# A hybrid layer on one core: row tiles of x prepared one by one, with the value projection between them

**Profiler page.** The page is one execution under the profiler, slowest core; times in us unless marked ns, Lnnn a source line. Parts: engine busy times, 40 slices in busy tenths (PEclk is TensorE's granted clock), DMA queues, the critical chain, the costliest instruction groups (busy, mean ns, idle before and its releaser), DMA issues.

```text
span 700.9 us, 9815 instructions
## 1 busy us (share of the span) xinstructions
PE 574.4 (82%) x3556; PEld 318.8 (45%) x3557; DVE 207.1 (30%) x480; ACT 185.5 (26%) x367; POOL 57.5 (8%) x153
## 2 busy tenths in 40 slices
PE   1699999999999969998996267989997859977800
PEld 1344444454446546556644254545544525544400
DVE  2210021667752263545244730110110010100025
ACT  5100145312331553343122031221221111211114
POOL 1000000000000110311221320000000000000045
PEclk9899999999999978998997579999999999999965
DMA  8933113031200073000057643999999999999763
GB/s 328 409 132 120 59 62 120 5 117 32 92 1 1 30 289 132 1 1 30 32 238 274 241 146 136 357 420 418 419 419 420 420 419 418 420 421 420 290 213 161
DMA packets 39287, 151.80 MB, mean 217 GB/s; under 512 B 3536, under 2 KB 3664, under 8 KB 30544
## 3 DMA queue, kind: packets, MB, share of 16 engines
q1 hardware_dynamic: 30768, 129.51, 46.2%
q10 hardware_dynamic: 6176, 13.37, 5.1%
q0 software_dynamic: 2304, 8.39, 3.6%
HBM read 133.70 MB, written 17.56 MB: 216 GB/s over the span
## 4 chain that ended last, share of the span: by engine, by line
PE 63%; DMA 13%; SPq 8%; DVE 6%; issue 4%; ACT 3%; POOL 1%; DVEq 1%; POOLq 0%; ACTq 0%
PE bank L568 16%; PE bank L786 12%; PE bank L570 10%; PE bank L725 8%; DMA arena<-in_w 7%; PE bank L800 5%; SPq L432 3%; DMA arena<-in_w_in 3%; SPq L433 3%; PE bank L698 2%; ACT arena L843 2%; PE bank L684 2%; DMA arena<-h_rows,idx 2%; SPq L436 1%; PE bank L742 1%
## 5 line engine op out<-in xcount | busy, mean ns | idle before, releaser
L843 ACT ACTIVATE arena<-bank 128x512 f32<-128x512 f32 (+3 forms) x180 | 82.8, 463 | 403.8 <-PE bank L786 106.5
L786 PE MATMUL bank<-arena 128*64 128x256 f32 x1120 | 141.3, 409 | 29.0 <-issue 16.8
L786 PEld LDWEIGHTS bank<-arena 128*64 128x64 f32 x1120 | 89.3, 147 | 74.3 <-issue 38.2
L568 PE MATMUL bank<-arena 128*128 128x512 f32 x256 | 114.3, 607 | 5.6 <-DMA arena<-in_w_in 5.6
L843 ACT ACTIVATE arena<-arena 128x1024 f32<-128x1024 f32 (+8 forms) x107 | 80.2, 762 | 102.8 <-DVE arena L1216 28.8
L570 PE MATMUL bank<-arena 128*128 128x512 f32 x192 | 85.6, 597 | 0.0
L568 PEld LDWEIGHTS bank<-arena 128*128 128x128 f32 x256 | 49.3, 194 | 66.7 <-issue 66.5
L800 PE MATMUL bank<-arena 128*64 128x512 f32 x280 | 66.6, 593 | 6.1 <-issue 2.4
L725 PE MATMUL bank<-arena 128*128 128x512 f32 x128 | 62.6, 617 | 1.3 <-issue 1.0
L1366 DVE TENSOR_TENSOR arena<-arena,bank 128x128 f32<-128x128 f32 x35 | 10.0, 287 | 170.2 <-ACT arena L843 170.2
L570 PEld LDWEIGHTS bank<-arena 128*128 128x128 f32 x192 | 35.4, 190 | 40.6 <-issue 40.0
(11 more groups left out here) (171 smaller groups left out, 410.3 us busy)
## 6 DMA issues: line engine op xcount, KB each, us to landing
arena<-in_w SPq DMA_DIRECT2D x96, 1024.0 KB, 23.4
arena<-in_w_in SPq DMA_DIRECT2D x7, 2048.0 KB, 20.2
expert_rows<-arena ACTq DMA_DIRECT2D x70, 128.0 KB, 6.3
expert_rows<-arena ACTq DMA_DIRECT2D x4, 1024.0 KB, 13.4
arena<-in_w_out SPq DMA_DIRECT2D x2, 2048.0 KB, 8.4
arena<-in_x SPq DMA_DIRECT2D x4, 512.0 KB, 5.2
arena<-in_rel_ext SPq DMA_DIRECT2D x1, 2048.0 KB, 9.4
h_rows<-arena SPq DMA_DIRECT2D x4, 512.0 KB, 2.8
```

The lines of the kernel that those rows point to most:

```text
L568: last = pe.matmul(ps[:], w[:, k, j * P:(j + 1) * P], hT[:, k, :], start=k == 0, stop=k == KD - 1)
L786: last = pe.matmul(ps[m * WIN:(m + 1) * WIN, 0:FF], xw[:, k, :], w13[:, m, k, :], start=k == 0, stop=k == KD - 1)
L843: return act.activation(out_, in_, f, **k)
```

**Starting point.**

| what | before |
|---|---|
| time, median of 3 runs | 701.02 us (700.18 to 706.42) |
| profiled execution, span | 700.9 us |
| TensorE matmul busy | 574.4 us, 82% |
| VectorE, ScalarE busy | 207.1 us, 185.5 us |
| mean granted TensorE clock | 0.917 |
| moved by DMA | 151.80 MB |

**Computes.**

```python
h = rms_norm(x, norm_mix_w)                       # x: 512 x 1024
proj = jnp.einsum('bsd,dc->bsc', h, w_in)         # w_in: 1024 x 3584
hq, hf, hi, hg, aq, ak, av = jnp.split(proj, IN_SPLITS, axis=-1)
y_rec = hgrn2_mixer(hq, hf, hi, hg, lb, gnorm_w)  # hi is the value group "v"
y_att = chunked_band_attention(aq, ak, av, rel_bias, attn_norm_w)
x = x + jnp.einsum('bsc,cd->bsd', jnp.concatenate([y_rec, y_att], axis=-1), w_out)
h = rms_norm(x, norm_ffn_w)
x = x + hierarchical_moe(h, w_group, w_expert, w1, w3, w2)   # 32 experts, top 2 of one group
return rms_norm(x, final_norm_w)
```

**Patch.** x arrives and is prepared tile by tile: each tile has its own inverse root, the scaling `xn` moves from ScalarE to VectorE, and TensorE transposes tile i+1 after it has projected tile i of the value group, which is now the first group. The order of the groups is v, f, q, ak, and the ring buffers move with it. In the queue of SyncE the first tile of x, the identity and the vectors come first, then the weights of v in two halves of 1 MB, then the other rows of x, the groups f, q and ak, and the rest of the tables. The zero rows move from the queue of ScalarE to that of SyncE, behind the load of aq, which waits for the end of v. ScalarE copies v first and takes the q tiles' SiLU between the gate terms.

```diff
--- before.py
+++ after.py
@@ -42,9 +42,9 @@
 V_MIX, V_LB, V_OUT, V_END = 0, 8, 12, 20
 ARENA = 52800
 
-GROUPS = ["f", "q", "v", "ak", "aq", "av", "g"]
+GROUPS = ["v", "f", "q", "ak", "aq", "av", "g"]
 GROUP_COL = {"q": 0, "f": 512, "v": 1024, "g": 1536, "aq": 2048, "ak": 2560, "av": 3072}
-GROUP_BUF = {"f": 0, "q": 1, "v": 2, "ak": 3, "aq": 0, "av": 1, "g": 2}
+GROUP_BUF = {"v": 0, "f": 1, "q": 2, "ak": 3, "aq": 0, "av": 1, "g": 2}
 
 
 def psum_plan():
@@ -59,7 +59,7 @@
         for half in range(2):
             use(2 + (2 * i + half) % 4, "xT", i, half)
     n = 0
-    for g in ("f", "q", "v", "ak"):
+    for g in GROUPS[:4]:
         for j in range(4):
             use(n % 2, g, j)
             n += 1
@@ -288,11 +288,12 @@
 
 
         x_in, cst_in, win_in = [sem(f"x_in{i}") for i in range(NT)], sem("cst_in"), [sem(f"win_in{b}") for b in range(4)]
+        id_in, v_in = sem("ident_in"), [sem("v_weights_in0"), sem("v_weights_in1")]
         wout_in, bias_in, bc_in = [sem("wout_in0"), sem("wout_in1")], sem("bias_in"), sem("bc_in")
         filled = [sem(f"bank_filled{b}") for b in range(8)]
         taken = [sem(f"bank_taken{b}") for b in range(8)]
         act_step, dve_step, pool_step = sem("act_step"), sem("dve_step"), sem("pool_step")
-        x_sq, x_root, xn_done = sem("x_squares"), sem("x_root"), sem("xn_done")
+        x_sq, xn_done = sem("x_squares"), sem("xn_done")
         zprep_a, zprep_v = sem("gate_terms_act"), sem("gate_terms_dve")
         lv_sub, lv_exp, lv_mul = sem("level_diff"), sem("level_exp"), sem("level_operands")
         sasm_done = sem("scores_placed")
@@ -412,18 +413,27 @@
                 b = GROUP_BUF[g]
                 sp.dma_start(ring[b], w_in_d[:, :, GROUP_COL[g]:GROUP_COL[g] + 512]).then_inc(win_in[b], 16)
 
-            for i in range(NT):
+            sp.dma_start(xs[:, 0, :], x_d[0]).then_inc(x_in[0], 16)
+            sp.dma_start(cst[:, 0:P], consts[:, 0:P]).then_inc(id_in, 16)
+            sp.dma_start(vec, vecs).then_inc(id_in, 16)
+            for part_k in range(2):
+                ks = slice(4 * part_k, 4 * part_k + 4)
+                sp.dma_start(ring[GROUP_BUF["v"]][:, ks, :], w_in_d[:, ks, GROUP_COL["v"]:GROUP_COL["v"] + 512]).then_inc(v_in[part_k], 16)
+            for i in range(1, NT):
                 sp.dma_start(xs[:, i, :], x_d[i]).then_inc(x_in[i], 16)
-            sp.dma_start(cst, consts).then_inc(cst_in, 16)
-            sp.dma_start(vec, vecs).then_inc(cst_in, 16)
+            for n in range(1, 4):
+                win(GROUPS[n], n)
+            sp.dma_start(cst[:, P:C_END], consts[:, P:C_END]).then_inc(cst_in, 16)
             sp.dma_start(wr, w_route).then_inc(cst_in, 16)
-            for n in range(4):
-                win(GROUPS[n], n)
+            wait_filled(sp, "v", 3)
+            win("aq", 4)
+            sp.wait_ge(cleared, 2)
+            for n in range(EXTRA * WIN // (2 * P)):
+                first = NE * WIN + n * 2 * P
+                sp.dma_start(Y[first:first + 2 * P].rearrange("(p r) d -> p (r d)", r=2), Sasm.rearrange("p b t -> p (b t)")).then_inc(e_out, 16)
             wait_filled(sp, "f", 3)
-            win("aq", 4)
+            win("av", 5)
             wait_filled(sp, "q", 3)
-            win("av", 5)
-            wait_filled(sp, "v", 3)
             win("g", 6)
             wait_filled(sp, "ak", 3)
             sp.dma_start(wout[0], w_out_d[:, :, 0:512]).then_inc(wout_in[0], 16)
@@ -550,8 +560,7 @@
         @block.tensor
         def _(pe):
 
-            pe.wait_ge(cst_in, 48)
-            for i in range(NT):
+            def turn_x(i):
                 pe.wait_ge(xn_done, i + 1)
                 for half in range(2):
                     ps = claim(pe, "xT", i, half)
@@ -573,12 +582,19 @@
 
             def begin(g):
                 n = GROUPS.index(g)
-                pe.wait_ge(win_in[GROUP_BUF[g]], 32 if n >= 4 else 16)
-
+                pe.wait_ge(win_in[GROUP_BUF[g]], 32 if n in (5, 6) else 16)
+
+            pe.wait_ge(id_in, 32)
+            turn_x(0)
             for i in range(NT):
-                wait_taken(pe, "xT", i, 0)
-                wait_taken(pe, "xT", i, 1)
-            for g in ("f", "q", "v", "ak"):
+                for half in range(2):
+                    wait_taken(pe, "xT", i, half)
+                    if i == 0:
+                        pe.wait_ge(v_in[half], 16)
+                    project("v", i, range(4 * half, 4 * half + 4))
+                if i + 1 < NT:
+                    turn_x(i + 1)
+            for g in ("f", "q", "ak"):
                 begin(g)
                 for j in range(4):
                     project(g, j)
@@ -738,6 +754,8 @@
                     wait_taken(pe, "hT2", i, 0)
                     wait_taken(pe, "hT2", i, 1)
                     ps = claim(pe, "logit", i)
+                    if i == 0:
+                        pe.wait_ge(cst_in, 32)
                     for k in range(KD):
                         last = pe.matmul(ps[:, 0:36], h2T[i % 2][:, k, :], wr[:, k, :], start=k == 0, stop=k == KD - 1)
                     fill(last, "logit", i)
@@ -868,48 +886,42 @@
                     act.wait_ge(x_sq, i)
                 a(part(AQ, 1024), xs[:, i, :], ACT.Square, accum_out=ssq[:, i:i + 1]).then_inc(x_sq, 1)
 
-            act.wait_ge(cleared, 2)
-            for n in range(EXTRA * WIN // (2 * P)):
-                first = NE * WIN + n * 2 * P
-                act.dma_start(Y[first:first + 2 * P].rearrange("(p r) d -> p (r d)", r=2), Sasm.rearrange("p b t -> p (b t)")).then_inc(e_out, 16)
-            act.wait_ge(x_root, 1)
-            for i in range(NT):
-                a(xn[i], xs[:, i, :], ACT.Copy, scale=rstd[:, i:i + 1]).then_inc(xn_done, 1)
-
+            def silu_q(j):
+                wait_filled(act, "q", j)
+                take(a(qT[:, j * 512:(j + 1) * 512], bank(("q", j))[:], ACT.Silu), "q", j)
+
+            def copy_v(j):
+                wait_filled(act, "v", j)
+                take(a(vtok[:, j, :], bank(("v", j))[:], ACT.Copy), "v", j)
+
+            def copy_ak(j):
+                wait_filled(act, "ak", j)
+                take(a(akT[:, j, :], bank(("ak", j))[:], ACT.Copy), "ak", j)
+
+
+            for j in range(4):
+                copy_v(j)
             act.wait_ge(zprep_v, 1)
             a(lbw[:, 4:8], lbw[:, 0:4], ACT.Exp).then_inc(zprep_a, 1)
             act.wait_ge(zprep_v, 2)
             a(lbw[:, 12:16], lbw[:, 8:12], ACT.Ln, scale=-1.0, bias=1.0).then_inc(zprep_a, 1)
             for j in range(4):
-                wait_filled(act, "q", j)
-                take(a(qT[:, j * 512:(j + 1) * 512], bank(("q", j))[:], ACT.Silu), "q", j)
-
-            def copy_v(j):
-                wait_filled(act, "v", j)
-                take(a(vtok[:, j, :], bank(("v", j))[:], ACT.Copy), "v", j)
-
-            def copy_ak(j):
-                wait_filled(act, "ak", j)
-                take(a(akT[:, j, :], bank(("ak", j))[:], ACT.Copy), "ak", j)
-
-
-            for j in range(4):
                 wait_taken(act, "f", j)
             a(L[0], bcum, ACT.Relu, scale=-1.0).then_inc(zprep_a, 1)
-            copy_v(0)
             act.wait_ge(zprep_v, 3)
             chain(a(L[1], L[1], ACT.Exp, scale=-1.0))
-            copy_v(1)
+            silu_q(0)
             a(L[1], L[1], ACT.Ln, bias=1.0).then_inc(zprep_a, 1)
-            copy_v(2)
+            silu_q(1)
             act.wait_ge(zprep_v, 5)
             act.wait_ge(zprep_a, 2)
             for h in range(RH):
                 a(kT[:, h * 512:(h + 1) * 512], L[1][:, h * 512:(h + 1) * 512], ACT.Exp, scale=-1.0,
                   bias=lbw[:, 12 + h:13 + h]).then_inc(zprep_a, 1)
-            copy_v(3)
+            silu_q(2)
             act.wait_ge(zprep_v, 6)
             chain(a(L[1], L[1], ACT.Exp, scale=-1.0))
+            silu_q(3)
             copy_ak(0)
             for h in range(RH):
                 ins = a(L[1][:, h * 512:(h + 1) * 512], L[1][:, h * 512:(h + 1) * 512], ACT.Ln,
@@ -1069,10 +1081,12 @@
                 steps[0] += 1
                 v.wait_ge(dve_step, steps[0])
 
-            v.wait_ge(x_sq, NT)
-            inverse_root(v, chain, root_scratch, 4, rstd, ssq, D).then_inc(x_root, 1)
-            v.wait_ge(cst_in, 48)
             for i in range(NT):
+                v.wait_ge(x_sq, i + 1)
+                chain(inverse_root(v, chain, root_scratch, 4, rstd[:, i:i + 1], ssq[:, i:i + 1], D))
+                v.tensor_scalar(xn[i], xs[:, i, :], rstd[:, i:i + 1], None, ALU.mult).then_inc(xn_done, 1)
+                if i == 0:
+                    v.wait_ge(id_in, 32)
                 for half in range(2):
                     ps = wait_filled(v, "xT", i, half)
                     w = vec[:, V_MIX + 4 * half:V_MIX + 4 * half + 4].unsqueeze(2).to_broadcast([P, 4, P])
@@ -1151,6 +1165,7 @@
             diff(0)
             diff(1)
             v.wait_ge(cleared, 2)
+            v.wait_ge(cst_in, 32)
             ps = wait_filled(v, "diag")
```

(11 more changed lines are left out.)

**After the run.** The kernel now needs 1.5% less time.

| what | before | after |
|---|---|---|
| time, median | 701.9 us (4 runs, 700.18 to 706.42) | 692.04 us (4 runs, 689.45 to 694.03) |
| ratio after/before, 95% interval | | 0.9851 [0.981, 0.9893] |
| profiled execution, span | 700.9 us | 690.2 us |
| mean granted TensorE clock | 0.917 | 0.922 |

The account below looks back on a forecast made before the run. TensorE was taken as the bound: value ends at 11.1 + 3.2 + 27.5 + 4.4 = 46.2 us, f and q at 101.1 instead of 110.81. This 9.7 us gain, carried to the end, gives 691.3 us, range 687.5 to 696.

Parts of the forecast that it names:

- The start of the first projection: Start of the kernel: first tile's squares, inverse root, scaling, transposes and product let projection start near 11.1 us.
- The scaling: First row tile on VectorE: at most twice the 0.74 us of one hT product, 1.5 us.
- four transposes and one product: First row tile, ahead of the first projection: transposes 0.65 us, product 0.74 us.
- The weights were there in time: First loads: 2.6 MB of first tile and both weight halves take 6.4 us at 409 GB/s, in time.
- The pauses between tiles: Value group: three times eight transposes with a remainder of the product, 1.45 us each, 4.4 us together.
- the root and the scaling of the next tile fit under a projection: Value group: roots and scalings of the next tile fit under a 6.87 us tile.
- The slow start: First projections: the first two groups took 58.16 us against 54.92 at full pace; the 3.24 us is kept.
- The rival, not seen: Value group: pauses keep TensorE at half clock, adding 24.3 us, about 716 us; slower by over 1% had chance 0.05.
- The zero rows, named but not priced: Queues during the 20.93 us first weight wait also carry 4 MB of zero rows; after the change they land far ahead of use.
- Behind the projections: After the first groups: TensorE order is the old one, later stages move together, so the 9.7 us gain should reach the end.

**Why the prediction was right.**

The forecast was 691.3 us and a gain of 9.7 us; measured were 692.04 us and 9.9 us.

**The main cause.** From its first projection (25.18 us before) to the end of the first four groups TensorE waits for nothing before the change, and after it only for 1.22 us between row tiles. So that end, and with it the time, goes with the start of the first projection and with the clock that TensorE then has. The first projection moved from 25.18 to 10.99 us: it no longer waits for the weights of f, which landed at 25.05 us, and a projection of v needs only one prepared row tile of x, whose first half is there at 10.98 us. Of these 14.19 us, 2.49 are given back by the end of the first four groups: in the value group pauses between row tiles and a slower first tile cost 5.72 us over the 27.46 of an undisturbed group, while f and q no longer pay the 3.24 us of their slow start. That leaves 11.70 us there, and 10.7 at the end of the profiled executions.

**What the parts are worth.** With the zero rows (the 4 MB of stores) alone moved behind later loads, the kernel before fell from 702.5 to 695.6 us, with a lead of 6.98 us at the end of the four groups. The rest of the change adds 131.29 - 126.57 = 4.72 us there (the two ends of the four groups). These shares belong to that order of adding them: with the zero rows moved back in the changed kernel the time stayed (691.4 us), because v's own weights are then early and the chain of waits has no transfer of a later group in it. So either remedy takes the late weights away. The tile order adds the part of the start below 21.0 us, when the transposed input `hT` is ready as a whole, and only with the projections between the tiles: with all transposes ahead of the first projection the kernel took 707.4 us. What the move of the scaling to VectorE alone is worth, and what the group order alone, no run shows.

**The start of the first projection: right.** The prediction added one tile's squares, inverse root, scaling, transposes and product to 11.1 us; it was 10.99. Two terms in it were off in opposite ways. The scaling took 0.75 us for the 1.5 allowed. For four transposes and one product it allowed 1.39 us, but TensorE runs all eight transposes of the tile ahead of the projection, and they took 1.94 us, where those of later tiles took 1.04. The weights were there in time, as forecast; with their load behind all rows of x TensorE waited 0.99 us for them.

**The pauses between tiles: right in size.** It said 1.45 us each. They were 1.22 us, and each later tile took 7.13 us instead of a quarter of 27.46 (6.87): 1.48 us together. Why a tile takes the 0.26 us more was not isolated. That the root and the scaling of the next tile fit under a projection held: the chain goes from a tile's projection straight to the next tile's transposes.

**The slow start: the term that was mis-sized.** The prediction read from the two first groups that "a slow start costs 3.24 us, which I keep". That cost belonged to the pause ahead of the old first projection, not to a first projection as such. TensorE had stood idle for 5.57 us, its granted clock fell to 0.50, and the first records took about 0.85 us instead of 0.43. With the zero rows moved the pause was 1.30 us, the clock stayed at 1.00, and the two groups took 55.17 instead of 58.16 us; when the weights of f were made late in another way, by loads of q and v ahead of them, with a pause of 6.91 us and no zero row in flight, the clock fell to 0.54 and the groups took 57.69 us. In the changed kernel no pause stands there, and the first tile costs 1.00 us extra, not 3.24. The Trainium skill, TensorE: Matmul & The Clock Gate, section "What's actually happening", says that idling takes the engine to half rate and sustained work brings it back. These runs agree, with a granted clock of 0.50 behind 5.57 us of pause, 0.88 in the next 5 us of work and 1.00 from then on, and 1.00 behind 1.30 us; the last section has pauses at the beginning of a kernel that the granted clock does not show. Mainly through this term the prediction was 2 us too low in its lead at the end of the four groups (9.7 against 11.7).

**The rival, not seen.** The pauses between the tiles were said to be able to hold TensorE at half its clock through the value group, with some 716 us. They are 1.22 us long, the granted clock was 1.00, and later tiles ran at 7.13 us.

**The zero rows, named but not priced.** The prediction wrote that the queues carry 4 MB of zero rows beside the first weights and drew no number from it. Moved alone, in the kernel before, they brought the first projection forward by 3.99 us and saved 2.99 us of slow matmuls. The Trainium skill, DMA: Bandwidth & Descriptors, section "Queues, rings and completion order", says that each DMA engine takes turns between the queues it has work for; by that rule a store issued later on another queue can delay a load issued earlier. These runs agree: the zero rows were issued from 9.16 us and the load of f at 4.11 us, and f landed at 25.05 us; without the zero rows it no longer held up TensorE at 21.19 us.

**Behind the projections: right within 1 us.** The lead of 11.70 us was 11.48 at the last row tile's output, 9.80 where the experts' rows are gathered, 10.87 at the first expert and 10.7 at the end. The other kernels carry their lead or lag in the same way: 6.98 us at the end of the four groups were 6.9 at the end with the zero rows alone moved, and with all transposes first a lag of 3.86 us (142.13 against 138.27) was 3.9. Four executions of the changed kernel have spans from 687.6 to 692.2 us, so this last microsecond is within what one kernel varies by; where it went was not isolated. That the result hit the forecast so closely is thus in part two errors of opposite sign: 2.0 us too little gain at the projections, 1.0 us (profiled executions) to 1.8 us (medians) lost behind them.

**What to carry to other kernels.**

At the start of a kernel whose matmul engine is then always busy, a microsecond by which the first long matmul starts earlier counts almost in full, once the pauses that the new order brings are taken off (here a lead of 11.70 us behind the projections became 10.7 at the end): list what releases it, a transfer or a computation, and look at what else is in the queues meanwhile, stores to rows that nobody reads for long above all. A pause of the matmul engine costs its length and then the clock, so a first wait cut from 5.6 to 1.3 us saved 7 us and not 4: the other 3 are matmuls that no longer ran at half the clock. Splitting a preparation into tiles multiplies its chains of small instructions (2.7 us each here, for one column as for four) and pays only if the matmuls of one tile cover the next.

**What the runs showed of the hardware.**

The granted clock in the profile's rows did not show the slow beginning of these kernels. In the changed kernel it is 1.00 in every window from 5 us on, but the first eight transposes took 1.94 us where later ones took 1.04, and the first tile 8.13 us where later ones took 7.13. This is the window with the slow part of that first tile, 10.99 to about 12.9 us:

```profile
10.00:15.00 5.00, 4.99 (x12) 2.45 (x11) 2.12 (x7) 1.93 (x3) 0.00 (x0) 1.00 1.03 413
```

With the same instructions of TensorE up to there, the first tile took 9.23 us in the run with the zero rows moved back, and 8.52 us in the one with the weights behind x. The zero rows hardly explain the 9.23 us, since the first of them was issued at 14.78 us and the slow matmuls ended at about 15.2. In the three kernels that prepare all rows of x together, the 32 transposes, again the same instructions, took 5.20 us (the kernel before), 6.21 (zero rows moved) and 5.60 (late f):

```profile
13.68 6.21 PE L563 MATMUL bank<-arena 128*128 128x128 f32 x32 [13.68 <-ACT arena L847]
```

```profile
14.66 5.60 PE L563 MATMUL bank<-arena 128*128 128x128 f32 x32 [14.66 <-ACT arena L847]
```

So this beginning differed by 1 us between profiled executions with equal matmuls. Each kernel was profiled once, so how far it differs within one kernel is not shown. With pauses of 4.1 to 6.6 us between the transposes of two tiles (all transposes ahead of the first projection) each group of eight took 1.94 to 1.98 us, again under a granted clock of 1.00, as this window shows:

```profile
20.00:25.00 5.00, 1.49 (x7) 1.49 (x8) 3.31 (x17) 0.00 (x0) 0.00 (x0) 1.00 1.05 387
```

The pace of equal instructions is the surer sign there. What sets it apart from the 0.50 of the kernel before was not tried.
